# A fifth place for the weights of one expert in a hybrid decoder step

## The chip, the cores and the metric

The kernel runs on one core of a Trainium2 chip. The metric is the device time of one launch, in microseconds (us). The kernel before takes 1134.62 us, the median of three runs (1134.60 to 1137.38 us).

## The reference

One decoder layer works on 512 prompt tokens and on eight short sequences of eight tokens each, 576 rows of 1024 channels in all, in float32. It first mixes tokens (two groups of heads with states, between two RMS norms and a gated residual) and then mixes channels with a mixture of 64 small experts. The change stands in the second part:

```python
def moe(h, w_router, b_router, we_g, we_u, we_d, ws_g, ws_u, ws_d):
    s = jax.nn.sigmoid(jnp.dot(h, w_router).astype(jnp.float32))
    ...                                    # 8 of 64 experts for each row, with weights that sum to 2.5
    def step(acc, blk):
        e, tok, wt = blk
        xb = h[tok]
        hb = jax.nn.silu(xb @ we_g[e]) * (xb @ we_u[e])
        return acc.at[tok].add(wt[:, None] * (hb @ we_d[e]).astype(jnp.float32)), None
    ...
    shared = (jax.nn.silu(h @ ws_g) * (h @ ws_u)) @ ws_d
    return (routed + shared.astype(jnp.float32)).astype(h.dtype)
```

`we_g` and `we_u` are 1024x256 for each expert and `we_d` is 256x1024, so an expert is 2 MB of gate and up weights and 1 MB of down weights, 192 MB for all 64.

## The kernel before, in words

The program is written engine by engine: each engine has its own list of instructions in a fixed order, and semaphores hold one engine until another has done its part. SyncE (SP) issues nearly all loads, GpSimd (POOL) issues the gathers and scatters of rows and the small loads and stores, TensorE (PE) multiplies, VectorE (DVE) and ScalarE (ACT) do the rest.

**The mixer** fills the first 440 us or so. Its constant tables (`TABLES`: "full", "samp" and "head"), a 512-word tile `adaC` (first rows of gains, later one state) and the small buffer `cvbuf` are tensors of their own. Most else is carved out of one large tensor, `mem` (34300 words in a partition), whose pieces are reused from stage to stage.

**The experts** follow. Experts are sorted by the number of their rows. Rank r in this order has a fixed room of `CAPS[r]` quarters of a block of 128 rows, so there are `NBK` = 48 blocks; a block belongs to one to four experts, `FIRSTB[r]` and `LASTB[r]` are the first and the last block of rank r. Ranks 0, 1 and 2 are always experts 0, 1 and 2; which expert has a later rank is known only when the router is done (`ptab`, announced by `tab_ready`), and SP reads it from there (`value_load`). For block b PE does, in this order: wait for the gate and up weights that begin there (`new_gu`, L1562), multiply (`up`, L1535, 16 steps of K on the four column groups), transpose the hidden rows of block b-1 (L1546), transpose the gathered rows of block b+1 (`x_T`, L1523), find the rows of block b+3 (`find_idx`, L1510), wait for the down weights of block b-1 (`new_dn`, L1567) and multiply by them (`down`, L1558).

**The order of loads.** An expert's weights stand in one of `WSLOTS` = 4 places, rank r in place r % 4. Places 0, 1 and 3 lie in `mem` (gate and up, then down); place 2 has its gate and up half in `x_sb` and its down half in `hT`. SP issues the loads of ranks 0 to 3 at the start of the stage (L599 to L609), and then one list that is sorted when the program is built (L610):

```python
for when, is_dn, r in sorted([(LASTB[r - WSLOTS] + 0.5, 0, r) for r in range(WSLOTS, NE)] +
                             [(LASTB[r - WSLOTS] + 2.0, 1, r) for r in range(WSLOTS, NE)]):
```

The gate and up half of rank r waits until `up` has used its place for the last time (semaphore `eup`, for rank r - 4), the down half until `down` has (`edn`). SP waits in the order of the list, and all loads of SP go into one queue.

**Gathers.** For each block POOL gathers 128 rows of 4 KB from `ffn_in_rows` (L764), up to three blocks ahead (`XG` = 3), and scatters 128 rows into `expert_out_rows` (L780).
**The end.** When all scatters have landed, the eight rows of each token are read back, summed, normalised and stored (from L640 on SP, from L1640 on PE).

Of the kernel before, what the change touches and what calls it, by code (L numbers as in the profile page):

```python
# [26 lines left out]
DH = 128  # L27
CW = 4
# [3 lines left out]
NE = 64  # L32
# [3 lines left out]
FE = 256  # L36
FJ = FE // P
BLK = 128
QS = 32
NPRE = 3  # L40
# [4 lines left out]
U = 12  # L45
WSLOTS = 4
XSLOT = 2
OVSLOTS = [0, 1, 3]
XG = 3
# [25 lines left out]
def pieces(b):  # L75
# [19 lines left out]
def width(shapes):  # L95
    return sum(cells(v) for v in shapes.values())
# [9 lines left out]
def carve(region, at, shape, rows=P, dt=F32):  # L106

    n = 1
    for s in shape:
        n *= s  # L110
    if dt != F32:
        n //= 2
    v = region[0:rows, at:at + n]
    if dt != F32:
        v = v.bitcast(dt)
    if len(shape) == 2:
        v = v.rearrange("p (a b) -> p a b", a=shape[0])
# [16 lines left out]
def build(nc, A, O, K):  # L134

    ctx = ExitStack()
    with ctx:
        def sb(name, shape, dt=F32):
            return ctx.enter_context(nc.sbuf_tensor(name, shape, dt))
# [13 lines left out]
        ident = sb("c_ident", [P, P])  # L153
        tabs = {k: sb("c_" + k, [r, width(v)]) for k, (r, v) in TABLES.items()}
        cst = {}
# [22 lines left out]
        woldr = sb("woldr", [H, NCH + NB])  # L178
        cvbuf = sb("cvbuf", [P, 2 * H * NB * (CW - 1)])
        n_in = sb("n_in", [NB * H, DH])  # L180
# [7 lines left out]
        negoff, at = carve(cst["cos"], 0, [NO])  # L188
# [6 lines left out]

        adaC = sb("adaC", [P, 512])
        NM = 34300
        mem = sb("mem", [P, NM])
        ring, at = carve(mem, 0, [2, KC * 512])
# [91 lines left out]
        w2_at = e_mix  # L291
# [5 lines left out]
        tgain, yend = carve(mem, yend, [D])  # L297
        W_AT = [0, WSZ, None, w2_at]
        gu_s, e_ = carve(mem, v_at, [2, KC, FE])
# [74 lines left out]
        ADA_ROWS = [None, adaB, adaA[:, 0, :]]  # L374
        ADA_GAIN = [None, adaC[:, :], adaA[:, 1, :]]
        GAINS = [None, [(0, "g_mix_post", 0), (1, "g_mix_post", 1)],
# [71 lines left out]
        def slot(r):  # L448

            return r % WSLOTS if r < NE else OVSLOTS[(r - NE) % len(OVSLOTS)]  # L450

        def loads_of(r):

            return r // WSLOTS + 1 if r < NE else NE // WSLOTS + (r - NE) // len(OVSLOTS) + 1

        def wview(r):

            if slot(r) == XSLOT:
                return x_flat[:, 0:2 * KC * FE].rearrange("p (c n) -> p c n", c=KC), dnX
            w = mem[:, W_AT[slot(r)]:W_AT[slot(r)] + WSZ]  # L460
            gu = w[:, 0:2 * KC * FE].rearrange("p (c n) -> p c n", c=KC)
            dn = w[:, 2 * KC * FE:WSZ].rearrange("p (j d) -> p j d", j=FJ)
# [43 lines left out]
        def _(sp):  # L506
# [34 lines left out]
            for k in TABLES:  # L541
                sp.dma_start(tabs[k][:, :], K[k]).then_inc(S["ld_const"], 16)
            for i in range(7, 10):
# [45 lines left out]
            def load_gate_up(r, e):  # L589
                gu, _ = wview(r)  # L590
                src = K["w_exp"][bass.ds(e, 1)].rearrange("a p n -> (a p) n")
                sp.dma_start(gu.rearrange("p c n -> p (c n)"), src).then_inc(S[f"ld_gu{slot(r)}"], 16)

            def load_dn(r, e):
                _, dn = wview(r)
                sp.dma_start(dn, one_expert("w_exp_down", e).rearrange("(p j) d -> p j d", j=FJ)).then_inc(S[f"ld_d{slot(r)}"], 16)

# [88 lines left out]
        def _(pool):  # L686
            pool.memset(ones[:, :], 1.0).then_inc(S["sets"], 1)
            pool.memset(epsc[:, :], EPS).then_inc(S["sets"], 1)
            pool.memset(adaB, 0.0).then_inc(S["sets"], 1)
            pool.memset(adaC[:, :], 0.0).then_inc(S["sets"], 1)  # L690

# [393 lines left out]
        def _(pe):  # L1085
# [476 lines left out]
            def new_gu(b):  # L1562
                for r in range(NE):
                    if FIRSTB[r] == b:
                        pe.wait_ge(S[f"ld_gu{slot(r)}"], 16 * loads_of(r))

            def new_dn(b):  # L1567
                for r in range(NE):
                    if FIRSTB[r] == b:
                        pe.wait_ge(S[f"ld_d{slot(r)}"], 16 * loads_of(r))  # L1570

            def body(n, j, s, i):
                whole = [(slice(0, BLK), 0, NE + j)]
                pe.wait_ge(S[f"ld_gu{slot(NE + j)}"], i * 64 + 16 * loads_of(NE + j))
# [4 lines left out]
                pe.wait_ge(S[f"ld_d{slot(NE + j)}"], i * 64 + 16 * loads_of(NE + j))  # L1579
                down(n, whole)  # L1580
# [101 lines left out]
        def _(dve):  # L1682
# [67 lines left out]
            dve.wait_ge(S["cv_t"], 1)  # L1750
            cp(cvbuf[:, :], ps[7][:, 0:2 * H * 24]).then_inc(S["cv_pad"], 1)
            dve.wait_ge(S["hT_ready"], NCH + 2)
# [10 lines left out]
            for b in range(NB):  # L1763
                i = cp(qk[:, :, PADP + b * PADS:PADP + b * PADS + CW - 1],
                       cvbuf[:, :].rearrange("p (c b w) -> p c b w", c=2 * H, b=NB)[:, :, b, :])
            step(i)
# [695 lines left out]
```

## Time and profile before

| | |
|---|---|
| median of 3 runs | 1134.62 us (1134.60 to 1137.38) |
| the profiled execution | 1135.58 us, its span 1133.8 us |
| PE busy | 1094.6 us, 97% of the span |
| DVE, ACT, POOL busy | 462.9, 236.5, 135.8 us |
| granted clock of PE, mean | 0.993 |
| moved by DMA | 337.16 MB, mean 297 GB/s |

All durations below are from the one profiled execution. "PE busy" is the time in which a matmul ran. A wait is idle time of an engine that ended when another engine or a DMA was done. For the expert stage (from 487 us on) both the matmuls and the DMA engines have to be looked at, since the page shows both near 9 tenths or more there.

### The profile page before, as it was taken

The page shows a single profiled execution, that of the slowest core. Times are in us where ns is not written, and L with a number is a line of the kernel's source. Part 1 is how long each engine was busy: PE and PEld are TensorE (multiplying, and loading weights), DVE is VectorE, ACT ScalarE, POOL GpSimd, SP SyncE. Part 2 cuts the span into 40 slices and gives each one's busy share as a digit, 9 for nine tenths or more (in the row PEclk, how much of TensorE's full clock was granted, in tenths as well). Part 3 has the DMA queues.
Part 4 walks back from the last instruction along what each step waited for, and adds up shares of the span by engine and source line. Part 5 has one row for each costly group of instructions (what it writes and reads, how often), then busy time and mean ns, then how long its engine had stood idle before and what let it go on. Part 6 is the DMA issues. An engine that isn't in the chain of part 4 may idle for free.

```text
span 1133.8 us, 16922 instructions
## 1 busy us (share of the span) xinstructions
PE 1094.6 (97%) x6443; PEld 575.2 (51%) x6443; DVE 462.9 (41%) x1286; ACT 236.5 (21%) x516; POOL 135.8 (12%) x163
## 2 busy tenths in 40 slices
PE   6999999999999999999999999999999999999886
PEld 3456677777877545744443443443343444343332
DVE  2218531665456545833274233223233232331157
ACT  4131331222233133111111111111111111111111
POOL 0200000000020110112112112111112111121100
PEclk9999999999999999999999999999999999999999
DMA  9857622022170382889999999999999999999897
GB/s 371 319 208 290 225 79 75 1 84 79 49 254 1 143 263 83 344 317 345 420 422 426 421 414 423 420 400 385 420 411 355 423 404 385 423 396 365 308 416 329
DMA packets 51654, 337.16 MB, mean 297 GB/s; under 512 B 9636, under 2 KB 14088, under 8 KB 30830
## 3 DMA queue, kind: packets, MB, share of 16 engines
q1 hardware_dynamic: 33710, 287.32, 63.1%
q0 software_dynamic: 17856, 48.68, 11.7%
q8 instruction: 54, 0.88, 0.3%
q14 instruction: 34, 0.28, 0.1%
HBM read 311.30 MB, written 37.24 MB: 307 GB/s over the span
## 4 chain that ended last, share of the span: by engine, by line
PE 87%; DMA 8%; DVE 2%; ACT 1%; issue 1%; SPq 0%; DVEq 0%; POOLq 0%; ACTq 0%
PE bank L1535 27%; PE bank L1558 15%; PE bank L1231 10%; PE bank L1250 5%; DMA mem<-in_w_exp_down 4%; PE bank L1523 3%; DMA mem<-expert_out_rows 3%; PE bank L1349 3%; PE bank L1350 3%; PE bank L1144 3%; PE bank L1467 3%; PE bank L1228 3%; PE bank L1119 1%; PE bank L1546 1%; PE bank L1314 1%; PE bank L1128 1%
## 5 line engine op out<-in xcount | busy, mean ns | idle before, releaser
L1535 PE MATMUL bank<-mem 128*32 128x512 f32 (+2 forms) x1424 | 306.1, 595 | 2.9 <-DMA mem<-k_w_exp 1.4
L1535 PEld LDWEIGHTS bank<-mem 128*32 128x32 f32 (+2 forms) x1424 | 100.3, 126 | 161.1 <-issue 158.8
L1558 PE MATMUL bank<-mem 128*32 128x512 f32 (+2 forms) x712 | 156.9, 596 | 2.4 <-DMA mem<-in_w_exp_down 2.4
L2221 DVE COPY mem<-bank 128x512 f32<-128x512 f32 x48 | 33.2, 692 | 290.6 <-PE bank L1523 290.6
L1535 PE MATMUL bank<-x_sb,mem 128*32 128x512 f32 (+2 forms) x480 | 141.6, 594 | 0.0
L1231 PE MATMUL bank<-hT,mem 128*128 128x288 f32 x512 | 133.3, 409 | 1.0 <-ACT mem L909 1.0
L1231 PEld LDWEIGHTS bank<-hT,mem 128*128 128x128 f32 x512 | 93.8, 190 | 25.8 <-issue 2.4
L1039 ACT ACTIVATE mem<-bank 128x256 f32<-128x256 f32 x48 | 18.4, 384 | 317.5 <-PE bank L1546 317.3
L1558 PEld LDWEIGHTS bank<-mem 128*32 128x32 f32 (+2 forms) x712 | 48.5, 126 | 59.9 <-issue 57.7
L1558 PE MATMUL bank<-hT,mem 128*32 128x512 f32 (+2 forms) x240 | 72.8, 596 | 1.1 <-ACT mem L1039 1.1
L1535 PEld LDWEIGHTS bank<-x_sb,mem 128*32 128x32 f32 (+2 forms) x480 | 43.7, 127 | 58.2 <-issue 58.2
L2236 DVE COPY hT<-bank 128x512 f32<-128x512 f32 x48 | 33.2, 691 | 86.4 <-PE bank L1558 86.3
L764 POOL DMA_INDIRECT mem<-ffn_in_rows,idxg x32 | 33.1, 1033 | 269.5 <-DVE idxs L2217 240.4
L780 POOL DMA_INDIRECT expert_out_rows<-hT,idxs x48 | 49.1, 1022 | 116.5 <-DVE hT L2236 102.4
L1045 ACT ACTIVATE hT<-bank 128x512 f32<-128x512 f32 x48 | 28.7, 597 | 143.3 <-PE bank L1558 143.3
L1250 PE MATMUL bank<-mem 128*128 128x512 f32 x128 | 56.3, 594 | 0.0
L2179 DVE SCALAR_TENSOR_TENSOR mem<-mem,c_full 128x160 bf16<-128x160 f32 (+3 forms) x77 | 43.9, 570 | 0.3 <-issue 0.3
L1349 PE MATMUL bank<-hT,mem 128*128 128x288 f32 x128 | 42.3, 412 | 0.0
L1350 PE MATMUL bank<-hT,mem 128*128 128x288 f32 x128 | 41.5, 406 | 0.0
L1250 PEld LDWEIGHTS bank<-mem 128*128 128x128 f32 x128 | 23.8, 190 | 27.5 <-issue 27.3
L1027 ACT ACTIVATE mem<-bank 128x512 f32<-128x512 f32 x48 | 28.7, 597 | 40.2 <-PE bank L1523 40.2
L2229 DVE SCALAR_TENSOR_TENSOR mem<-mem,wtab,bank 128x128 f32<-128x128 f32 x96 | 29.4, 347 | 17.2 <-ACT mem L1033 17.2
(403 smaller groups left out, 1286.4 us busy)
## 6 DMA issues: line engine op xcount, KB each, us to landing
mem<-k_w_exp SPq DMA_DIRECT2D x48, 2048.0 KB
mem<-in_w_exp_down SPq DMA_DIRECT2D x48, 1024.0 KB
x_sb<-k_w_exp SPq DMA_DIRECT2D x16, 2048.0 KB
mem<-k_w_ada SPq DMA_DIRECT2D x8, 2048.0 KB, 9.4
hT<-in_w_exp_down SPq DMA_DIRECT2D x16, 1024.0 KB
mem<-k_w_in SPq DMA_DIRECT2D x7, 2048.0 KB, 9.5
mem<-expert_out_rows SPq DMA_DIRECT2D x6, 2048.0 KB, 16.8
mem<-k_w_head SPq DMA_DIRECT2D x4, 2048.0 KB, 18.5
```

The costliest lines, as they stand in the source:

```text
L780: pool.indirect_dma_start(y_d[:, :], bass.IndirectOffsetOnAxis(idxs[:, q:q + 1], 0), yo[:, q % 2, :], None, bounds_check=T * TOPK - 1, oob ...
L1144: i = mm(ps[t][:, :], hT[:, k, t * P:(t + 1) * P], ring[:, 0, k * 512:(k + 1) * 512], start=k == 0, stop=k == KC - 1)
L1228: i = mm(bank[0:n, 0:2 * DH], hT[:, k, c * P:c * P + n], w[:, k, 2 * DH * hf:2 * DH * (hf + 1)], start=k == 0, stop=k == KC - 1)
L1231: i = mm(bank[:, 0:TH], w[:, k, c * P:(c + 1) * P], hT[:, k, hf * TH:(hf + 1) * TH], start=k == 0, stop=k == KC - 1)
L1250: i = mm(y_half(t, hf), yT(k)[:, t * P:t * P + n], wo[:, k, hf * 512:(hf + 1) * 512], start=k == 0, stop=k == 2 * H - 1)
L1349: mm(A0[:, 0:TH], st, hT[:, k, 0:TH], start=k == 0, stop=k == KC - 1)
L1350: i = mm(A1[:, 0:TH], st, hT[:, k, TH:T], start=k == 0, stop=k == KC - 1)
L1467: i = mm(ps[bu if m else bg][:, 0:TH], gu_s[:, m, k, j * P:(j + 1) * P], hT[:, k, hf * TH:(hf + 1) * TH], start=k == 0, stop=k == KC - 1)
L1523: i = tr(ps[c // 4][:, (c % 4) * BLK:(c % 4 + 1) * BLK], xg[g][:, c * P:(c + 1) * P], ident[:, :])
L1535: i = mm(bank[sl, :], xT[:, j % 2, c * BLK + sl.start:c * BLK + sl.stop], wview(r)[0][:, c, :], start=c == 0, stop=c == KC - 1)
L1558: i = mm(ps[4 + hf][sl, :], hhT[:, k * BLK + sl.start:k * BLK + sl.stop], wview(r)[1][:, k, hf * 512:(hf + 1) * 512], start=k == 0, stop=k ...
L2179: return stt(pm, p.to_broadcast([P, NT, w]), off, iota[:, 0:w].unsqueeze(1).to_broadcast([P, NT, w]), ALU.add, ALU.is_equal)
```

## The change

The number of places goes from 4 to 5. Place 4 has its gate and up half (4096 words) behind the end of `mem`, which grows by that much, and its down half, `dn4` (2048 words), behind the last two modulation rows `bcG` in words of `mem` that were unused. Place 4 uses two semaphores that the head of the kernel had used before (`ld_a1` and `ld_a2`, which stand at 32 by then), so the counts that PE waits for come from `gu_count` and `dn_count`. The first loads now have rank 4 among them, and rank r of the sorted list waits for rank r - 5.

```diff
-WSLOTS = 4
+WSLOTS = 5
 XSLOT = 2
+XSLOT2 = 4
...
+        NEXT = 2 * KC * FE
+        mem = sb("mem", [P, NM + NEXT])
+        tabs = {"full": sb("c_full", [P, width(TABLES["full"][1])])[:, :]}
+        ext = NM
+        for k in ("samp", "head"):
+            tabs[k], ext = carve(mem, ext, [width(TABLES[k][1])], TABLES[k][0])
+        adaC, ext = carve(mem, ext, [512])
+        cvbuf, ext = carve(mem, ext, [NCVB])
...
-        W_AT = [0, WSZ, None, w2_at]
+        W_AT = [0, WSZ, None, w2_at, NM]
...
         bcG, e_ = carve(mem, e_, [2, D])
-        at += NT * D
-        assert e_ <= at
+        dn4, e_ = carve(mem, e_, [FJ, D])
+        at = max(at + NT * D, e_)
...
-            return r // WSLOTS + 1 if r < NE else NE // WSLOTS + (r - NE) // len(OVSLOTS) + 1
+            return r // WSLOTS + 1 if r < NE else len(range(slot(r), NE, WSLOTS)) + (r - NE) // len(OVSLOTS) + 1
...
+        GU_LOADED = [("ld_gu0", 0), ("ld_gu1", 0), ("ld_gu2", 0), ("ld_gu3", 0), ("ld_a1", 32)]
+        DN_LOADED = [("ld_d0", 0), ("ld_d1", 0), ("ld_d2", 0), ("ld_d3", 0), ("ld_a2", 32)]
...
-            id3 = sp.value_load(ptab[0:1, NPRE:NPRE + 1], min_val=0, max_val=NE - 1)
+            id3, id4 = [sp.value_load(ptab[0:1, r:r + 1], min_val=0, max_val=NE - 1) for r in (NPRE, NPRE + 1)]
             load_gate_up(NPRE, id3)
+            load_gate_up(NPRE + 1, id4)
             sp.wait_ge(S["gu_mm"], NSH)
             load_dn(XSLOT, XSLOT)
             load_dn(NPRE, id3)
+            load_dn(NPRE + 1, id4)
...
-    nc = bacc.Bacc("TRN2", target_bir_lowering=False, num_devices=1)
+    nc = bacc.Bacc("TRN2", target_bir_lowering=False, num_devices=1, dynamic_dma_scratch_size=8192)
```

The engines' other instructions stay as they are, but for SP's order. At the start of the expert stage, on SP, before (`k_w_exp` is gate and up, `in_w_exp_down` is down; place 2 is the one with `x_sb` and `hT`; the semaphores waited for stand in brackets):

```order
L592 DMA x_sb<-k_w_exp 128x4096 [waits st_x]
L605 TENSOR_LOAD c_full [waits tab_ready]
L605 ISA x2
L592 ISA
L592 DMA mem<-k_w_exp 128x4096
L596 DMA hT<-in_w_exp_down 128x2048 [waits gu_mm]
L596 ISA
L596 DMA mem<-in_w_exp_down 128x2048
L613 TENSOR_LOAD c_full
L613 ISA x2
L592 ISA [waits eup]
```

The same place in the changed kernel:

```order
L616 DMA x_sb<-k_w_exp 128x4096 [waits st_x]
L629 TENSOR_LOAD c_full [waits tab_ready]
L629 ISA x2
L629 TENSOR_LOAD c_full
L629 ISA x2
L616 ISA
L616 DMA mem<-k_w_exp 128x4096
L616 ISA
L616 DMA mem<-k_w_exp 128x4096
L620 DMA hT<-in_w_exp_down 128x2048 [waits gu_mm]
L620 ISA
L620 DMA mem<-in_w_exp_down 128x2048
```

A second number is read ahead of rank 3's load, and rank 4's 2 MB now stand behind rank 3's and ahead of the down halves of ranks 2 and 3; rank 4's down half follows them.

Some 70 us into the stage, on SP, before: the gate and up halves of ranks 11 and 12, and then, as the last two rows, the down halves of ranks 9 and 10.

```order
L592 ISA [waits eup]
L592 DMA mem<-k_w_exp 128x4096
L613 TENSOR_LOAD c_full
L613 ISA x2
L592 ISA [waits eup]
L592 DMA mem<-k_w_exp 128x4096
L596 ISA [waits edn]
L596 DMA mem<-in_w_exp_down 128x2048
L596 ISA [waits edn]
L596 DMA hT<-in_w_exp_down 128x2048
```

In the changed kernel: the gate and up half of rank 11, the down halves of ranks 8 and 9, and the gate and up half of rank 12, which has place 2 now.

```order
L616 ISA [waits eup]
L616 DMA mem<-k_w_exp 128x4096
L620 ISA [waits edn]
L620 DMA mem<-in_w_exp_down 128x2048
L620 ISA [waits edn]
L620 DMA mem<-in_w_exp_down 128x2048
L639 TENSOR_LOAD c_full
L639 ISA x2
L616 ISA [waits eup]
L616 DMA x_sb<-k_w_exp 128x4096
```

The down half of rank 9 waits for `down` of block 3 (the last of rank 4) in place of block 4 (the last of rank 5), and it stands ahead of rank 12's gate and up half and no longer behind it.

## Rows read from the trace of the kernel before

**Rows 1.** The page: busy time by engine, and the span in 40 slices.
```profile
PE 1094.6 (97%) x6443; PEld 575.2 (51%) x6443; DVE 462.9 (41%) x1286; ACT 236.5 (21%) x516; POOL 135.8 (12%) x163
...
DMA  9857622022170382889999999999999999999897
```

**Rows 2.** Waits of PE, 500 to 1060 us: total us, times, longest.
```profile
PE bank L1558 <- DMA mem<-in_w_exp_down: 2.4, 2, 1.4
PE bank L1535 <- DMA mem<-k_w_exp: 1.4, 1, 1.4
```

**Rows 3.** Timeline of PE at these waits: start us, us, instruction, idle time before it.
```profile
581.12 1.13 PE L1558 MATMUL bank<-mem 128*128 128x512 f32 x2 [1.42 <-DMA mem<-in_w_exp_down]
706.93 1.06 PE L1535 MATMUL bank<-mem 128*32 128x512 f32 x8 [1.38 <-DMA mem<-k_w_exp]
716.50 1.07 PE L1558 MATMUL bank<-mem 128*32 128x512 f32 x8 [1.03 <-DMA mem<-in_w_exp_down]
```

**Rows 4.** The chain of work that ended last: start us, us, what.
```profile
559.54 21.54 DMA mem<-in_w_exp_down
...
692.94 23.46 DMA mem<-in_w_exp_down
```

**Rows 5.** Stretches: us, busy time by engine, granted clock, DMA share, GB/s.
```profile
500.00:512.00 12.00, 12.00 (x55) 5.92 (x54) 2.64 (x8) 1.59 (x4) 2.34 (x2) 0.95 0.77 302
512.00:524.00 12.00, 12.00 (x58) 5.69 (x58) 3.89 (x12) 2.04 (x5) 2.04 (x2) 1.00 0.88 326
524.00:536.00 12.00, 12.00 (x63) 4.84 (x61) 3.50 (x10) 1.93 (x5) 2.01 (x2) 1.00 0.91 335
536.00:560.00 24.00, 24.00 (x219) 8.92 (x212) 6.91 (x21) 3.70 (x8) 4.03 (x4) 1.00 1.00 418
...
720.00:860.00 140.00, 140.00 (x951) 60.10 (x948) 41.04 (x117) 22.10 (x48) 23.34 (x23) 1.00 0.98 397
```

**Rows 6.** Waits of SP ahead of its loads: total us, times, longest.
```profile
SPq L592 <- PE bank L1535: 258.7, 41, 11.2
SPq L596 <- PE bank L1558: 211.8, 41, 15.0
```

**Rows 7.** Timeline of SP at the start of the stage: start us, us, load.
```profile
484.77 0.36 SPq L592 DMA_DIRECT2D mem<-k_w_exp  x1
487.34 0.33 SPq L596 DMA_DIRECT2D hT<-in_w_exp_down  x1
```

**Rows 8.** Timeline of POOL there: the gather of block 1.
```profile
484.02 1.64 POOL L764 DMA_INDIRECT mem<-ffn_in_rows,idxg  x1 [1.03 <-DVE idxs L2217]
```

**Rows 9.** Its time to landing, from a view of that line and moment alone.
```profile
DMA to landing us min/median/max: 12.0/12.0/12.0
```

**Rows 10.** The same for all 48 gathers.
```profile
DMA to landing us min/median/max: 8.0/10.6/12.3
```

**Rows 11.** The chain there: start us, us, what.
```profile
494.38 1.72 issue
...
498.05 8.63 PE bank L1535 x16
...
511.63 6.87 PE bank L1535 x16
...
523.44 7.02 PE bank L1535 x32
```

**Rows 12.** Two stretches there, columns as in rows 5.
```profile
494.30:497.70 3.40, 1.40 (x19) 1.09 (x18) 0.49 (x1) 0.49 (x1) 0.00 (x0) 1.00 1.03 417
497.70:501.20 3.50, 3.15 (x4) 1.51 (x5) 2.40 (x10) 0.38 (x2) 1.14 (x1) 0.51 1.05 442
```

**Rows 13.** SP's reading of an expert's number: ns min/median/max, first and last start.
```profile
L613 SPq TENSOR_LOAD <-c_full x60: 171/269/610, 488.2 to 1037.8; - x60
```

**Rows 14.** The page: transfers that POOL issues, KB each, us to landing.
```profile
out<-x_sb POOLq DMA_DIRECT2D x8, 256.0 KB, 6.9
```

**Rows 15.** Waits of POOL, longest in total first.
```profile
POOL mem L764 <- DVE idxs L2217: 240.4, 30, 9.9
```

More of the change, by code:

```diff
@@ L153, in build @@
         ident = sb("c_ident", [P, P])
-        tabs = {k: sb("c_" + k, [r, width(v)]) for k, (r, v) in TABLES.items()}
+        NM = 34300
+        NCVB = 2 * H * NB * (CW - 1)
+        NEXT = 2 * KC * FE
[6 more added lines that the diff above has]
+        cvbuf, ext = carve(mem, ext, [NCVB])
+        assert ext <= NM + NEXT
         cst = {}
@@ L178, in build @@
         woldr = sb("woldr", [H, NCH + NB])
-        cvbuf = sb("cvbuf", [P, 2 * H * NB * (CW - 1)])
         n_in = sb("n_in", [NB * H, DH])
@@ L193, in build @@
         assert at + NE + NO <= T
-        adaC = sb("adaC", [P, 512])
-        NM = 34300
-        mem = sb("mem", [P, NM])
         ring, at = carve(mem, 0, [2, KC * 512])
@@ L374, in build @@
         ADA_ROWS = [None, adaB, adaA[:, 0, :]]
-        ADA_GAIN = [None, adaC[:, :], adaA[:, 1, :]]
+        ADA_GAIN = [None, adaC, adaA[:, 1, :]]
         GAINS = [None, [(0, "g_mix_post", 0), (1, "g_mix_post", 1)],
@@ L459, in wview, with gu_sem, dn_sem, gu_count @@
                 return x_flat[:, 0:2 * KC * FE].rearrange("p (c n) -> p c n", c=KC), dnX
-            w = mem[:, W_AT[slot(r)]:W_AT[slot(r)] + WSZ]
-            gu = w[:, 0:2 * KC * FE].rearrange("p (c n) -> p c n", c=KC)
-            dn = w[:, 2 * KC * FE:WSZ].rearrange("p (j d) -> p j d", j=FJ)
-            return gu, dn
+            at_ = W_AT[slot(r)]
+            gu = mem[:, at_:at_ + 2 * KC * FE].rearrange("p (c n) -> p c n", c=KC)
+            if slot(r) == XSLOT2:
+                return gu, dn4
+            dn = mem[:, at_ + 2 * KC * FE:at_ + WSZ].rearrange("p (j d) -> p j d", j=FJ)
+            return gu, dn
+        GU_LOADED = [("ld_gu0", 0), ("ld_gu1", 0), ("ld_gu2", 0), ("ld_gu3", 0), ("ld_a1", 32)]
+        DN_LOADED = [("ld_d0", 0), ("ld_d1", 0), ("ld_d2", 0), ("ld_d3", 0), ("ld_a2", 32)]
+        def gu_sem(r):
+            return S[GU_LOADED[slot(r)][0]]
+        def dn_sem(r):
+            return S[DN_LOADED[slot(r)][0]]
+        def gu_count(r):
+            return GU_LOADED[slot(r)][1] + 16 * loads_of(r)
+        def dn_count(r):
+            return DN_LOADED[slot(r)][1] + 16 * loads_of(r)
         def load_down(sp, dn, d, s):
@@ L541, in _ @@
             for k in TABLES:
-                sp.dma_start(tabs[k][:, :], K[k]).then_inc(S["ld_const"], 16)
+                sp.dma_start(tabs[k], K[k]).then_inc(S["ld_const"], 16)
             for i in range(7, 10):
@@ L591, in load_gate_up @@
                 src = K["w_exp"][bass.ds(e, 1)].rearrange("a p n -> (a p) n")
-                sp.dma_start(gu.rearrange("p c n -> p (c n)"), src).then_inc(S[f"ld_gu{slot(r)}"], 16)
+                sp.dma_start(gu.rearrange("p c n -> p (c n)"), src).then_inc(gu_sem(r), 16)
             def load_dn(r, e):
                 _, dn = wview(r)
-                sp.dma_start(dn, one_expert("w_exp_down", e).rearrange("(p j) d -> p j d", j=FJ)).then_inc(S[f"ld_d{slot(r)}"], 16)
+                sp.dma_start(dn, one_expert("w_exp_down", e).rearrange("(p j) d -> p j d", j=FJ)).then_inc(dn_sem(r), 16)
             for r in range(2):
@@ L689, in _ @@
             pool.memset(adaB, 0.0).then_inc(S["sets"], 1)
-            pool.memset(adaC[:, :], 0.0).then_inc(S["sets"], 1)
+            pool.memset(adaC, 0.0).then_inc(S["sets"], 1)
             def ada_rows(g):
@@ L1564, in new_gu @@
                     if FIRSTB[r] == b:
-                        pe.wait_ge(S[f"ld_gu{slot(r)}"], 16 * loads_of(r))
+                        pe.wait_ge(gu_sem(r), gu_count(r))
             def new_dn(b):
@@ L1569, in new_dn @@
                     if FIRSTB[r] == b:
-                        pe.wait_ge(S[f"ld_d{slot(r)}"], 16 * loads_of(r))
+                        pe.wait_ge(dn_sem(r), dn_count(r))
             def body(n, j, s, i):
                 whole = [(slice(0, BLK), 0, NE + j)]
-                pe.wait_ge(S[f"ld_gu{slot(NE + j)}"], i * 64 + 16 * loads_of(NE + j))
+                pe.wait_ge(gu_sem(NE + j), i * 64 + gu_count(NE + j))
                 up(n, j, whole)
@@ L1578, in body @@
                 hh_T(n)
-                pe.wait_ge(S[f"ld_d{slot(NE + j)}"], i * 64 + 16 * loads_of(NE + j))
+                pe.wait_ge(dn_sem(NE + j), i * 64 + dn_count(NE + j))
                 down(n, whole)
@@ L1750, in _ @@
             dve.wait_ge(S["cv_t"], 1)
-            cp(cvbuf[:, :], ps[7][:, 0:2 * H * 24]).then_inc(S["cv_pad"], 1)
+            cp(cvbuf, ps[7][:, 0:2 * H * 24]).then_inc(S["cv_pad"], 1)
             dve.wait_ge(S["hT_ready"], NCH + 2)
@@ L1764, in _ @@
                 i = cp(qk[:, :, PADP + b * PADS:PADP + b * PADS + CW - 1],
-                       cvbuf[:, :].rearrange("p (c b w) -> p c b w", c=2 * H, b=NB)[:, :, b, :])
+                       cvbuf.rearrange("p (c b w) -> p c b w", c=2 * H, b=NB)[:, :, b, :])
             step(i)
```

## The prediction

> **What bounds the kernel now.** I read the page first. PE is busy for 97% of the span, and in the last half of the slices the DMA engines are too: nearly all digits there are 9 [rows 1]. So two limits stand close together in the expert stage, and the next question is which of them PE ever waits for. The list of PE's waits between 500 and 1060 us answers it: the weights of experts hold PE back three times, 2.4 us in two waits for a down half and 1.4 us in one for a gate and up half [rows 2]. The timeline puts them at 581.12 us (1.42 us), 706.93 us (1.38 us) and 716.50 us (1.03 us) [rows 3]. Together that is 3.83 us, and it is all that a better supply of weights can win in the stage's steady part, since PE works through the rest of it.
>
> Why do they come so late? The chain shows the two down halves from issue to landing: 21.54 us from 559.54 and 23.46 us from 692.94 [rows 4], for 1 MB which at 418 GB/s takes 2.5 us. So they stand in a queue behind other loads. The stretches show the queue's history [rows 5]: the DMA engines are busy for 0.77, 0.88 and 0.91 of three stretches of 12 us from 500 to 536 us, and for 1.00 of the next. Up to 536 us they had time to spare while SP waited for a place to come free; in the whole run SP waits 258.7 us ahead of gate and up halves and 211.8 us ahead of down halves, each time for PE [rows 6]. From 720 us on the share falls to 0.98 and PE no longer waits. So the weights are short by a few us for a while, after idle time that wasn't used.
>
> **The change, part by part.** *Issue one expert earlier.* Rank r waits for rank r - 5. The down half of rank 9, the one that PE waits for at 581.12, could be issued after block 3 and not after block 4. That is one block earlier, and blocks start 11.8 us apart (511.63 to 523.44) [rows 11]. But it can't land 11.8 us earlier, since the queue's bytes come first. What it wins is the idle time which the extra 3 MB fill: 12 x (0.23 + 0.12 + 0.09) = 5.3 us of full DMA [rows 5]; 3 MB take 7.5 us at 418 GB/s, so they are enough to fill it. From then on each load is up to 5.3 us earlier as long as the engines stay full. PE, without the first wait, is 1.42 us earlier at 707 us and 2.80 us earlier at 716 us, so the queue has to be ahead by 1.42, 2.80 and 3.83 us at the three places. 5.3 us covers all three, with 1.5 us to spare at the last. Value: -3.83 us. Bounds: none of it (0), if the early loads don't fill the idle time, and no more than -3.83 us.
>
> *The start of the stage.* At 484.77 SP issues the 2 MB of rank 3, and at 487.34 the down halves [rows 7]. The gather of block 1 was issued at 484.02 [rows 8] and landed 12.0 us later [rows 9], at 496.0. PE is idle for 1.72 us from 494.38 until just after that [rows 11], and then the granted clock is 0.51, the lower of its two levels (1.2 GHz), from 497.7 to 501.2 us after a stretch in which PE was busy for 1.40 of 3.40 us [rows 12]; block 1's `up` takes 8.63 us where a later one takes 7.02 [rows 11], 1.61 us more. This place costs 3.33 us now. The change puts rank 4's 2 MB between rank 3's and the down halves, and another 1 MB behind them, so the same gather shares the engines with more bytes in larger rows. The other gathers pass through full engines in 8.0 to 12.3 us [rows 10]; this one stands near the top of that already, so I take +0.5 us, a little over the 0.3 us that is left to the top. Against it works that SP reads a second number first, 0.27 us and a little more [rows 13], by which rank 3's load starts later. Bounds: -3.33 us, if the gather lands before PE wants it; and from above the whole 3 MB pass ahead of it (+7.5 us) and PE's clock stays low for another stretch (+1.6 us), +9.1 us. The down half of rank 2, now some 5 us (2 MB at 418 GB/s) further back, is wanted only after block 3's `up` at 523.44 [rows 11], more than 30 us after its issue.
>
> *Half of the descriptor scratch.* Taken as 0. POOL's longest series is nine stores of 128x4 rows around 320 us, eight of them the 256 KB ones of which one takes 6.9 us to land [rows 14], and nothing on PE waits for them; in the expert stage POOL waits for DVE's indices ahead of its gathers (240.4 us) [rows 15], and a gather is issued about two blocks, 24 us, ahead of its use while it lands in 10.6 us [rows 10]. So each could lose some 11 us unseen; if that cover were gone, each of 48 blocks would pay what is over it. The Trainium skill ("Debugging Trainium Hangs", Descriptor Overflow) says that too many descriptors for the 16 KiB scratch hang POOL's queue; no run here shows it, and it is weighed with this part's rival below.
>
> *Tables, `adaC` and `cvbuf` inside `mem`, other counts to wait for.* The same loads and instructions at other addresses, 0. The stage's end stays: the last rank in place 2 is 62 with four and with five places, so the reload of `x_sb` begins after the same block.
>
> **Sum.** The profiled execution takes 1135.58 us, its span 1133.8 us. -3.83 + 0.5 gives 1132.25 us for such an execution. The median of the runs is 0.96 us under the profiled one, so 1131.3 us.
>
> **The rivals.**
> - *The queue is not far enough ahead.* SP issues in one order: a load whose place is free stands behind one that still waits, and the share of 1.00 after 536 us [rows 5] says that a queue filled early only stays full. For it: the spare of 1.5 us is worked out from shares with two digits. Against it: SP's waits are many and none is over 15.0 us [rows 6], and all later loads keep their order. If 2 of the 3.83 us stay, 1133.1 us; in the extreme 1135.1 us.
> - *The start loses its wait.* The later start of rank 3's load lets the gather through before 494.38. Then -3.83 - 3.33: 1127.5 us. Against it: the gather would have to be 1.7 us faster while more bytes are queued.
> - *The start is lost (the other side).* Gather 1 falls behind the 3 MB of rank 4. PE stands idle for up to 7.5 us more, and the clock stays at its lower level for another stretch: 1134.62 - 3.83 + 7.5 + 1.6 = 1139.9 us. For it: this is the one gather without time to spare (0.1 us between landing and use). Against it: other gathers get through full engines within 12.3 us [rows 10]. It makes the kernel slower from a delay of 3.8 us on, without a second stretch of low clock, and by more than 0.3% from 5.6 us with one.
> - *The scratch is too small.* POOL would be held before gathers or scatters; the point is the same 11 us of cover, and if each of 48 blocks lost 0.2 us beyond it, the sum would be 1131.3 + 9.6 = 1140.9 us.
>
> **How the numbers follow.** 0.3% of 1134.62 is 3.4 us, about what a measurement of this kernel can tell from no change; the bounds are 1131.2 and 1138.0 us. The forecast has 0.60, its own range is 1129.8 to 1132.9 us and a little over half of it lies under 1131.2. The queue not far enough ahead has 0.20 (all within 0.3%), the start without its wait 0.10 (all faster), the start lost 0.08 (half of it slower, half within), the scratch 0.02 (slower). Faster: 0.34 + 0.10 = 0.44; slower: 0.06; I move 0.03 from the middle to slower, since the start is a place with no row for the changed order: 0.44, 0.47, 0.09. The range of 1127.5 to 1136.0 us holds the forecast, the second and the third case, and the near part of the lost start.
>
> **What would show it.** In the changed profile PE's waits between 500 and 1060 us should hold no wait for `k_w_exp` or `in_w_exp_down`; the DMA share should be near 1.0 from 500 to 536 us; SP's load of rank 4 should stand less than a microsecond behind that of rank 3; POOL's gathers should still land in 8 to 13 us and its stores around 320 us at the same pace. The idle time ahead of block 1's transposes (L1523 before) should be 1.7 to 2.7 us, with one stretch of low clock. I am wrong if PE still waits for weights between 560 and 720 us, if that early idle time is over 5 us or gone, or if waits at the end, behind 1060 us, have changed by more than 1 us.

## The result and the profile after

The changed kernel takes 1125.47 us (median of 4 runs, 1122.65 to 1127.06) against 1134.61 us of the kernel before (4 runs): a ratio of 0.9921, with a 95% interval of 0.9905 to 0.9937. It is 9.1 us faster. 1131.3 us was forecast, and the range ended at 1127.5 us.

The page of the profiled execution (1126.64 us), with the lines that answer to [rows 1]:

```profile
span 1124.8 us, 16922 instructions
...
PE 1094.1 (97%) x6443; PEld 575.1 (51%) x6443; DVE 462.7 (41%) x1286; ACT 236.4 (21%) x516; POOL 135.3 (12%) x163
...
DMA  9857622021170273899999999999999999999598
```

PE does the same work in a span that is 9.0 us shorter. To see where they went I cut both traces at the transposes with which a block's work on PE begins (L1523 before, L1549 after), by their start times:

| stretch | before, us | after, us | shorter by |
|---|---|---|---|
| up to block 0 | 485.30 | 485.15 | 0.15 |
| block 0 to block 2 | 21.44 | 18.39 | 3.05 |
| block 2 to block 47 | 542.32 | 536.98 | 5.34 |
| block 47 to the last instruction | 84.71 | 84.30 | 0.41 |

The row that holds block 0 to block 2 is called the start below, the next one the steady part. The last row is no effect: over all kernels below this stretch takes 83.1 to 85.1 us, whatever was changed. The 2.59 us wait for DVE after the shared expert's matmuls at the end of the kernel before has no counterpart after, but those 32 matmuls then take 15.81 us in place of 14.12, with a granted clock of 0.50 from 1064.1 to 1067.5 us.

**The steady part.** PE's waits between 500 and 1060 us of the changed kernel (total us, times, longest), which answer to [rows 2]:

```profile
PE bank L1584 <- ACT mem L1065: 1.1, 1, 1.1
```

No weight is waited for any more; this one wait is the last block's, and in the kernel before it stands just behind 1060 us. The stretches, columns as in [rows 5], and the last two as in [rows 12]:

```profile
500.00:512.00 12.00, 12.00 (x56) 5.91 (x55) 3.70 (x11) 1.85 (x4) 2.00 (x2) 1.00 1.02 429
512.00:524.00 12.00, 12.00 (x64) 5.27 (x64) 3.40 (x9) 1.85 (x4) 2.03 (x2) 1.00 1.01 427
524.00:536.00 12.00, 12.00 (x79) 4.78 (x79) 3.41 (x9) 1.85 (x4) 2.02 (x2) 1.00 1.00 417
...
494.30:497.70 3.40, 2.64 (x21) 1.77 (x22) 1.95 (x8) 0.87 (x2) 0.00 (x0) 1.00 1.00 422
497.70:501.20 3.50, 3.50 (x10) 1.54 (x9) 0.94 (x3) 0.00 (x0) 1.20 (x1) 1.00 0.97 403
```

The DMA engines, at 0.77, 0.88 and 0.91 before [rows 5], are full, as the prediction wanted. The last two rows hold the surprise: PE is busy for 2.64 of 3.40 us at the place where it was for 1.40, and behind it the granted clock is 1.00 and not 0.51.

**The start.** SP's loads and POOL's gather of block 1 there (start us, us, instruction), which answer to [rows 7] and [rows 8]:

```profile
485.14 0.89 SPq L616 DMA_DIRECT2D mem<-k_w_exp  x2
487.25 0.34 SPq L620 DMA_DIRECT2D hT<-in_w_exp_down  x1
```

```profile
483.83 1.63 POOL L790 DMA_INDIRECT mem<-ffn_in_rows,idxg  x1 [1.03 <-DVE idxs L2243]
```

The view of that line and moment gives its landing, and the chain (start us, us, what) the idle time that it ends; they answer to [rows 9] and [rows 11]:

```profile
DMA to landing us min/median/max: 10.5/10.5/10.5
```

```profile
494.30 0.14 issue
494.44 1.08 PE bank L1549 x8
...
496.38 7.11 PE bank L1561 x16
...
508.43 6.87 PE bank L1561 x16
```

The gather lands 10.5 us after its issue in place of 12.0, with 3 MB more in the queue, and PE stands idle for 0.14 us in place of 1.72. Rank 3's load is issued 1.31 us after the gather (483.83 to 485.14); before it was 0.75 us (484.02 to 484.77). This gap decides which of the two is done first, as the experiments show. Rank 3's load, on SP's queue, takes

```profile
DMA to landing us min/median/max: 9.4/9.4/9.4
```

and lands at 494.54, just behind the gather at 494.35. In the kernel before it lands at 494.59, and the gather comes 1.4 us later, at 496.02.

**A wait without its name.** 5.34 us is more than the three waits of 3.83 us. The view of [rows 2] has a third line, which [rows 2] leaves out:

```profile
PE bank L1535 <- issue: 0.8, 1, 0.8
```

By block, the kernel before is longer by 1.48 us in block 8, 0.29 in block 15, 1.02 in 17, 1.58 in 18 and 1.07 in 19, 5.44 us together; the others even out. Blocks 8, 18 and 19 hold the three waits of [rows 3]. Block 17's is this row of PE's timeline of the kernel before (the instruction's start and time, and the idle time ahead of it):

```profile
693.55 0.64 PE L1535 MATMUL bank<-mem 128*32 128x512 f32 x4 [0.81 <-issue]
```

The label says that PE waited for nothing that the profile shows. But this is the start of block 17's `up`, ahead of which PE waits for the gate and up weights of ranks 23 and 24, and in the trace rank 24's load lands at 693.46 us. In the same way rank 21's lands at 668.72 and block 15's `up` starts at 668.82; PE's idle time there is under 0.1 us and stands in no list. So five blocks were held back by weights; one of the waits had no name and one no row.

### The profile page after: what moved, and what is told of

Same layout as the page of the kernel before. It is cut to its first block, busy times and chain, and to the rows that moved or that the text cites. A ratio compares the mean times of both kernels' runs of the same rounds, so it can differ in the third digit from the quotient of the medians.

```text
span 1124.8 us, 16922 instructions
## 1 busy us (share of the span) xinstructions
PE 1094.1 (97%) x6443; PEld 575.1 (51%) x6443; DVE 462.7 (41%) x1286; ACT 236.4 (21%) x516; POOL 135.3 (12%) x163
## 4 chain that ended last, share of the span: by engine, by line
PE 91%; DMA 4%; DVE 2%; ACT 1%; issue 1%; SPq 0%; DVEq 0%; POOLq 0%; ACTq 0%
PE bank L1561 30%; PE bank L1584 15%; PE bank L1257 10%; PE bank L1276 5%; PE bank L1549 4%; DMA mem<-expert_out_rows 3%; PE bank L1375 3%; PE bank L1376 3%; PE bank L1170 3%; PE bank L1493 3%; PE bank L1254 3%; PE bank L1145 1%; PE bank L1572 1%; PE bank L1340 1%; PE bank L1154 1%; PE bank L1128 1%
## 5 line engine op out<-in xcount | busy, mean ns | idle before, releaser
L1561 PE MATMUL bank<-x_sb,mem 128*32 128x512 f32 (+2 forms) x416 | 99.3, 594 | 0.0
L1065 ACT ACTIVATE mem<-bank 128x256 f32<-128x256 f32 x48 | 18.4, 384 | 313.0 <-PE bank L1572 312.8
L1561 PEld LDWEIGHTS bank<-x_sb,mem 128*32 128x32 f32 (+2 forms) x416 | 32.2, 127 | 49.4 <-issue 49.4
L1584 PE MATMUL bank<-hT,mem 128*32 128x512 f32 (+2 forms) x208 | 51.0, 596 | 1.1 <-ACT mem L1065 1.1
## 6 DMA issues: line engine op xcount, KB each, us to landing
mem<-k_w_head SPq DMA_DIRECT2D x4, 2048.0 KB, 18.4
```

Of the source, the lines that this page charges most:

```text
L1561: i = mm(bank[sl, :], xT[:, j % 2, c * BLK + sl.start:c * BLK + sl.stop], wview(r)[0][:, c, :], start=c == 0, stop=c == KC - 1)
L1584: i = mm(ps[4 + hf][sl, :], hhT[:, k * BLK + sl.start:k * BLK + sl.stop], wview(r)[1][:, k, hf * 512:(hf + 1) * 512], start=k == 0, stop=k ...
```

## The experiments

Each ratio is to the kernel before, run on the same chip, with its 95% interval; the medians of the kernel before were 1133.4 to 1133.9 us there. "The gap" is the time from gather 1's issue to that of rank 3's load.

### The second read alone

```diff
+            sp.value_load(ptab[0:1, NPRE + 1:NPRE + 2], min_val=0, max_val=NE - 1)
             load_gate_up(NPRE, id3)
```

The kernel before with a second read whose number isn't used.

> The kernel before (four places), but SP reads a second expert's number (and drops it) ahead of rank 3's gate and up load, as the changed kernel does; rank 3's load is issued some 0.4 us later, nothing else changes. Theory A (the later issue of rank 3's load lets the gather of block 1 through before PE wants it): the idle 1.7 us ahead of block 1's transposes and the stretch of low clock behind it go, 3.2 to 3.3 us, so 1131.4 us; the three or four waits for weights between 560 and 720 us stay. Theory B (the smaller scratch or the moved memory makes the gather faster) and theory C (the gather runs faster while no down halves are beside it): 1134.6 us, the idle 1.7 us stays.

1131.83 us, 0.9975 [0.9963, 0.9986]. SP's row of rank 3's load, the gather's landing (issued at 482.85), and PE's waits from 480 to 1060 us:

```profile
484.17 0.36 SPq L592 DMA_DIRECT2D mem<-k_w_exp  x1
```

```profile
DMA to landing us min/median/max: 10.5/10.5/10.5
```

```profile
PE bank L1559 <- DMA mem<-in_w_exp_down: 2.5, 2, 1.5
PE bank L1536 <- DMA mem<-k_w_exp: 1.4, 1, 1.4
PE bank L1536 <- issue: 0.8, 1, 0.8
...
PE bank L1524 <- issue: 0.2, 1, 0.2
```

The gap is 1.32 us and the idle time 0.2 us, with no low clock behind it; block 0 to block 2 takes 18.39 us, as in the changed kernel. All weight waits stay, the one without a name too. The order of landing is that of the changed kernel too: the gather at 493.32 and rank 3's load at 493.53. So one read of a number on SP, with no fifth place and no 3 MB more, gives the whole gain at the start and nothing of the other.

### The read put back behind the load

```diff
-            id3, id4 = [sp.value_load(ptab[0:1, r:r + 1], min_val=0, max_val=NE - 1) for r in (NPRE, NPRE + 1)]
+            id3 = sp.value_load(ptab[0:1, NPRE:NPRE + 1], min_val=0, max_val=NE - 1)
             load_gate_up(NPRE, id3)
+            id4 = sp.value_load(ptab[0:1, NPRE + 1:NPRE + 2], min_val=0, max_val=NE - 1)
             load_gate_up(NPRE + 1, id4)
```

> The changed kernel with the second number read behind rank 3's load: rank 3's load at the moment of the kernel before, rank 4's about 0.5 us behind it. Theory A: the idle time ahead of block 1's transposes is back, 1.7 us and the low clock behind it, 1125.5 + 3.3 = 1128.8 us. Theories B and C: no idle time there, 1125.5 us. The steady part has no wait for weights under any of them.

1128.01 us, 0.9956 [0.9932, 0.9979]. The gap is 0.74 us again; the gather lands after 13.0 us and PE is idle for 2.7 us, the loss that the prediction had bounded from 1.7 to 2.7 us. Block 0 to block 2 takes 20.91 us; from block 2 to 47 it is 536.81 us, with no wait for weights. The two halves of the gain are separate. The stretch with the idle time and the one behind it:

```profile
494.30:497.70 3.40, 1.07 (x12) 0.94 (x14) 0.00 (x0) 0.00 (x0) 0.00 (x0) 1.00 1.01 428
497.70:501.20 3.50, 2.88 (x16) 1.40 (x17) 2.88 (x10) 0.87 (x2) 0.48 (x1) 1.00 0.97 399
```

PE is busy for even less of the first than in [rows 12], and yet the granted clock of the second is 1.00, where the kernel before had 0.51.

Rank 3's load and the gather, issued at 484.30 and 483.56, land after

```profile
DMA to landing us min/median/max: 9.5/9.5/9.5
DMA to landing us min/median/max: 13.0/13.0/13.0
```

so the gather outlasts rank 3's load by 2.7 us (493.80 to 496.54), and rank 4's 16 KB rows stand behind that load. In the two kernels below with the same gap and 8 KB rows of a down half in that place (five places without the early 3 MB, four places in the new layout) it outlasts it by 1.3 and 1.4 us. These are single executions, but they fit what the prediction worked out for larger rows, 1 us or so.

### Rank 4's load behind the down halves

```diff
             load_gate_up(NPRE, id3)
-            load_gate_up(NPRE + 1, id4)
...
             load_dn(NPRE, id3)
+            load_gate_up(NPRE + 1, id4)
```

> The changed kernel with rank 4's gate and up load moved behind the down halves of ranks 2 and 3, so that the down halves run beside the gather of block 1 as in the kernel before; both numbers are still read ahead of rank 3's load. Theory C: the gather lands later, the idle 1.7 us and the low clock are back, 1128.8 us. Theories A and B: 1125.5 us.

1126.20 us, 0.9929 [0.9902, 0.9956]. The gap is 1.31 us, the landing 10.4 us, block 0 to 2 takes 18.36 us. The gather lands at 494.10 and rank 3's load at 494.31 us. With this gap, what stands behind rank 3's load in SP's queue makes no difference to the gather, which is done before that load. The prediction's estimate by a rule of the Trainium skill ("DMA: Bandwidth & Descriptors", Queues, rings and completion order), 1 us more beside larger rows, doesn't show here: 10.5 us with 16 KB rows behind rank 3's, 10.4 with 8 KB ones. It is for a gather that outlasts rank 3's load, as where the read is put back.

### Rank 3's load much later

```diff
+            sp.wait_ge(S["gu_mm"], NSH)
             load_gate_up(NPRE, id3)
             load_gate_up(NPRE + 1, id4)
-            sp.wait_ge(S["gu_mm"], NSH)
```

Both gate and up loads, of ranks 3 and 4, now wait until the shared expert's `up` is done.

> The changed kernel with the gate and up loads of ranks 3 and 4 issued behind the wait for the shared expert's last multiplication, 2.1 us later, ahead of the down halves. Theory A: the gather of block 1, 12 us to landing with rank 3 issued 0.75 us behind it and 10.5 us with 1.3 us, lands in 7 to 9.5 us with 3.4 us; PE gains nothing by it, since block 0 ends at 494.3 us anyway, so 1125.5 us. Rival (10.5 us is the floor of a gather beside full engines, and the second number's reading time does something else): landing at 10.4 us again, 1125.5 us too. In both the steady part has no wait for weights, since the lead of a whole place is 7.5 us and 2 us of it are given up.

1126.53 us, 0.993 [0.9914, 0.9947]. The gap is 3.6 us, and the gather's landing and PE's waits from 480 to 1060 us are

```profile
DMA to landing us min/median/max: 5.8/5.8/5.8
```

```profile
PE bank L1584 <- ACT mem L1065: 1.1, 1, 1.1
PE bank L1561 <- issue: 0.7, 1, 0.7
PE bank L1561 <- DVE mem L2247: 0.6, 1, 0.6
```

A gather with the engines more to itself needs little over half the time. But with 10.5 us it was already in time, so there is nothing to win (18.05 us from block 0 to 2), and loads issued 2.2 us later bring a weight wait back, which no theory had expected: the 0.7 us at 735.67, in block 21, behind rank 29's load, which lands at 735.58. So the lead in the queue isn't boundless. 2.2 us less 0.7 us is the prediction's 1.5 us to spare, but that was worked out for 716 us and from too small a sum of waits, so the agreement is luck.

### Gather 1 ahead of the spread

Between gathers 0 and 1 POOL issues the spread of the modulation rows, 768 KB: one row of 4 KB copied to 128 partitions, and eight rows to eight partitions each. Here it comes after gather 2, in the kernel before.

```diff
-                if n == 0:
+                if n == XG - 1:
                     pool.wait_ge(S["ld_bc"], 3 * SPREAD + 16)
                     spread(pool, bcG, 5, S["ld_bc"])
```

> The kernel before with the spread of the last modulation rows (768 KB, issued by POOL between the gathers of blocks 0 and 1) moved behind the gather of block 2. Theory A in its finer form (gather 1 stands behind that spread in POOL's queue, and the spread runs slowly while rank 3's load begins): gather 1 lands within 8 us of its issue, the idle time ahead of block 1's transposes and the low clock go, 1133.9 - 3.1 = 1130.8 us. Rival (it is the sharing with rank 3's 16 KB rows alone that makes the gather slow, the spread doesn't matter): landing stays above 10 us and the idle time above 1 us, 1133.9 us.

1131.34 us, 0.9979 [0.997, 0.9989]. With a gap of 0.76 us the landing is 10.5 us, and block 0 to 2 takes 18.40 us. The time came as expected, the landing didn't: under 8 us was expected. With the spread still ahead but rank 3's load 3.6 us behind, the landing was 5.8 us, so the load has a large part in the 10.5. Both the spread and the load delay this gather; moving the spread behind it, or the load 0.55 us further back, is enough.

Over all kernels with the spread ahead of gather 1 the landing orders itself by the gap: 11.4, 11.5, 12.0 and, with rank 4's 2 MB behind rank 3's, 13.0 us at 0.74 to 0.75 us; 10.4 to 10.5 at 1.3 us (five kernels); 5.8 at 3.6 us. In the first four the gather lands 1.3 to 2.7 us behind rank 3's load, in the others ahead of it.

### Five places without the early 3 MB

```diff
+            def freed(r):
+                return LASTB[max(r - WSLOTS, 0)]
+
-            for when, is_dn, r in sorted([(LASTB[r - WSLOTS] + 0.5, 0, r) for r in range(WSLOTS, NE)] +
+            for when, is_dn, r in sorted([(freed(r) + 0.5, 0, r) for r in range(4, NE)] +
...
-                    sp.wait_ge(S["eup"], LASTB[r - WSLOTS] + 1)
+                    sp.wait_ge(S["eup"], freed(r) + 1)
...
```

Rank 4 is loaded when block 0 has used its weights, as before, and its number is read there.

> Five places, but rank 4 is loaded only behind block 0's first multiplication, at the moment when the kernel before loads it (the start of SP's list is that of before, with one number read). Theory on the steady part (a place more fills the DMA's idle time from 500 to 536 us, and that lead covers all waits for weights): rank 4 and rank 5 are issued together at 494.5 us, the DMA share is near 1.0 from 500 us on, and no wait for weights is left, 5.3 us under the kernel before. Rival (the lead comes from the 3 MB that are issued before 494 us): waits of 2 us or more between 560 and 720 us are back. The start: theories A and C 1.7 us idle and 3.3 us lost, so 1129 us in all; theory B no idle time, 1125.5 to 1126 us.

1126.73 us, 0.9931 [0.9905, 0.9956]. The stretch from 500 us and PE's waits from 480 to 1060 us:

```profile
500.00:512.00 12.00, 12.00 (x55) 5.85 (x55) 3.71 (x11) 1.85 (x4) 2.00 (x2) 1.00 1.00 422
```

```profile
PE bank L1550 <- issue: 1.2, 1, 1.2
PE bank L1585 <- ACT mem L1066: 1.1, 1, 1.1
PE bank L1562 <- DVE mem L2248: 0.6, 1, 0.6
```

Block 2 to 47 takes 536.86 us. The lead comes from the idle time behind 500 us, as the prediction had it; the 3 MB ahead of it are not needed. At the start the gap is 0.74 us and the idle time 1.2 us, this time with no low clock behind (granted clock 1.00 from 497.7 to 501.2 us), so the start takes 19.37 us, and the time is 2.3 us under the 1129 us that were expected with it.

### Four places in the new layout

```diff
-WSLOTS = 5
+WSLOTS = 4
```

with the first loads of the kernel before. Tables, `adaC`, `cvbuf` and the 8192 bytes of scratch stay as in the changed kernel.

> The changed kernel with four places again and the first loads of the kernel before: the moved memory, the tables inside it and the halved scratch stay, the fifth place and the second number read do not. Theory: addresses and scratch are worth nothing, so the time is that of before (1133.9 us in the last runs), with the waits for weights between 560 and 720 us and with the late gather of block 1 (11.4 to 13.0 us to landing, 1.2 to 2.7 us idle). Rival (the moved memory or the scratch is part of the gain): 1128 to 1131 us, with fewer waits in one of the two places.

1133.03 us, 0.9982 [0.9964, 1.0001]. All weight waits are back, the two down halves with 2.1 us, the labelled gate and up wait with 1.3 us and the unlabelled one with 0.7 us; the idle time at the start is 1.3 us with a low clock behind it. The layout and the halved scratch give and cost nothing that can be told.

### Down halves a block later

```diff
-                                         [(LASTB[r - WSLOTS] + 2.0, 1, r) for r in range(WSLOTS, NE)]):
+                                         [(LASTB[r - 4] + 2.0, 1, r) for r in range(WSLOTS, NE)]):
...
-                    sp.wait_ge(S["edn"], LASTB[r - WSLOTS] + 1)
+                    sp.wait_ge(S["edn"], LASTB[r - 4] + 1)
```

Only gate and up halves use the fifth place for an earlier issue.

> The changed kernel with down halves issued as late as with four places (rank r waits for the down of rank r - 4), gate and up halves as in the change (r - 5). The kernel before lost about 5.4 us in the steady part: waits for two down halves (1.42 and 1.03 us), for gate and up halves 1.38 us, and some 1.1 us that the list of waits does not put down to a DMA. Theory (what counts is the lead of the whole queue, since it is full from 500 us on): a down half that is issued a block later lands behind fewer bytes, the lead of the gate and up halves stays, and at most 1 us of waits is left, 1125.5 to 1126.5 us. Rival (the moment of issue of each half decides): both waits for down halves stay, 2.4 us, 1128 us.

1131.86 us, 0.9985 [0.9972, 0.9997]. I expected the lead of the queue alone to carry the down halves. It didn't. PE's waits of 480 to 1060 us, and the chain of work around the longer one:

```profile
PE bank L1584 <- DMA mem<-in_w_exp_down: 5.4, 2, 3.6
```

```profile
690.56 23.43 DMA mem<-in_w_exp_down
714.07 1.93 PE bank L1584 x8
```

The waits for down halves are longer than in the kernel before (1.8 and 3.6 us), and the load takes 23.43 us from issue to landing, as in [rows 4]. Issued a block later it stands behind further gate and up halves, of which each is 2 MB. So the fifth place pays through both: the filled idle time, and the earlier issue that each down half gets by it.

### Five places and the gather ahead of the spread

The edit of "Gather 1 ahead of the spread", in the changed kernel.

> The changed kernel with the spread of the last modulation rows moved behind the gather of block 2, as in gather_first. Theory (the spread ahead of it costs gather 1 about 1.5 us, the sharing with rank 3's and rank 4's rows the rest): gather 1 lands in 9 to 9.5 us, the idle 0.14 us ahead of block 1's transposes goes, nothing else is to be won there: the same time as the changed kernel within 0.5 us, 1125 to 1126 us. Rival (the moved spread delays gathers 2 and 3 or takes from the lead of the weights): a wait of 0.5 us or more between 495 and 760 us, 1126.5 us or more.

1130.46 us, 0.9969 [0.9956, 0.9982], slower than the changed kernel. The start is as short as in any (18.05 us from block 0 to 2), but a wait of 3.2 us for a down half appears at 566.39 us, with a low clock from 567.1 to 570.5 us behind it; block 7 takes 4.93 us more. PE's waits from 480 to 1060 us, and the stretch in which the spread now runs:

```profile
PE bank L1584 <- DMA mem<-in_w_exp_down: 3.2, 1, 3.2
```

```profile
500.00:506.00 6.00, 6.00 (x42) 3.21 (x41) 1.76 (x6) 1.25 (x3) 0.00 (x0) 1.00 1.05 294
```

The spread lands from 500.8 to 507.9 us. The DMA engines are full and move 294 GB/s; in the changed kernel they move 418 GB/s in the same 6 us. So the spread's rows take the engines' time here too, and they take it from the weights.

### The changed kernel again

> The changed kernel once more, beside the same runs of the kernel before as its variant. Both theories: 1125.5 us, 0.992 of the kernel before, no wait for weights from 500 to 1060 us and gather 1 landing in 10.3 to 10.7 us. A landing above 11.5 us would show that the early start is a matter of chance and not of the order of issue.

1125.76 us (6 runs, 1124.82 to 1126.73), 0.9928 [0.991, 0.9946]; the landing is 10.4 us, block 0 to 2 takes 18.36 us and block 2 to 47 536.86 us. Both halves of the gain are there again.

### The spread at block 32

```diff
-                if n == 0:
+            for b in range(NBK):
+                if b == 32:
                     pool.wait_ge(S["ld_bc"], 3 * SPREAD + 16)
                     spread(pool, bcG, 5, S["ld_bc"])
-            for b in range(NBK):
```

In the kernel before:

> The kernel before (four places) with the spread of the last modulation rows issued by POOL at block 32 and not at the start of the stage; with four places the DMA engines have idle time up to 536 us, where the spread was. Theory (the spread costs the gather of block 1 and nothing else, since the later lack of weights comes from places that aren't free): the start gains 3.1 us, the waits for weights between 560 and 720 us stay as they are, 1133.7 - 3.1 = 1130.6 us, as in gather_first. Rival (the spread's slow transfer takes from the lead of the weights with four places too): the waits shrink by 1.5 to 2 us as well, 1129 us.

1132.77 us, 0.9993 [0.9978, 1.0009]. Block 0 to 2 takes 18.33 us, but a new wait of 1.4 us stands ahead of the last block's `up`, which starts at 1051.84 when the last rank's gate and up load lands (1051.75), and the end takes 85.1 us. All other weight waits stay. The gain at the start shows in the trace and not in the time, whose interval has room for some of it.

In the changed kernel:

> The changed kernel with the spread at block 32. Theory (DMA engines move 294 to 350 GB/s while the spread runs and 420 otherwise; where the lead of the weights is built up this costs lead, at block 32 there is time to spare): gather 1 lands in 9.5 to 10 us, no wait for weights anywhere, and the start gains what is left there, 0.3 us: 1125.2 to 1125.7 us, the same as the changed kernel; the moved spread alone, in five_gather_first, cost 4.7 us because it ran at 500 us. Rival (any move of the spread makes POOL's gathers or scatters late): a wait of over 1 us near block 32 (about 870 us) or elsewhere, 1127 us or more.

1126.67 us, 0.9936 [0.9911, 0.996]: 18.00 us from block 0 to 2, 536.88 us from block 2 to 47, with a wait of 1.1 us at the same place, behind the same load. It is no better than the changed kernel, and no other version is.

## Why the prediction was wrong

**The step that failed: "so I take +0.5 us" at the start.** It measured -3.05 us. The prediction named the effect, "SP reads a second number first, 0.27 us and a little more, by which rank 3's load starts later", set it against 3 MB more in the queue, and let the bytes decide. The runs show the reverse. The read sets rank 3's load 0.55 us further back. With that the gather lands 0.2 us ahead of that load, in all five kernels with a gap of 1.3 us, and the bytes behind the load don't reach it: 10.5 us with 3 MB more and 10.5 us without (the second read alone), 10.4 us in another order (rank 4's load behind the down halves). With the read put back the gap is 0.74 us, the gather lands 2.5 us later, and the start is lost. The rival "the start loses its wait", with 1127.5 us and a chance of 0.10, is what happened. Its price of 3.33 us was near what was measured, and its counterargument ("would have to be 1.7 us faster while more bytes are queued") was the wrong one: the gather was 1.5 us faster, and PE's idle time fell to 0.14 us. The term for larger rows was not baseless: where the read is put back and the gather does outlast rank 3's load, it lands 1.0 us later than in the kernel before. But of the 12.0 us of that kernel's gather only the last 1.4 lay behind rank 3's load, and not "the last third". [Rows 7] and [rows 8] held the 0.75 us gap, and nothing in them said that it was the number to watch.

**A term that was mis-sized: -3.83 us for the weights.** It measured -5.34 us. The mechanism stood (idle DMA time before 536 us is filled, later loads come earlier, no weight wait is left; five places without the early 3 MB and four places in the new layout show it from both sides). The sum took the three waits with a DMA's name. It left out one of 0.81 us, whose line stood in the view of [rows 2], and block 15's 0.29 us, which stood in no list; both ended with a landing just the same. With these two it is 4.93 us; the rest is that blocks 8, 17, 18 and 19 are 0.04 to 0.21 us longer than their waits. So "all that a better supply of weights can win" was too little. The reason given was incomplete too: not only the queue's lead, also the earlier issue of each down half counts (down halves a block later).

Either error alone would have left the time inside the range, at 1127.8 or 1129.8 us; together they put it below.

**What was right.** Rank 4's load stands 0.55 us behind rank 3's; gathers land in 10.6 us at the median and 12.3 at most, as in [rows 10] (which holds the 32 of 48 gathers whose landing the trace has); the scratch, the layout and the end are worth nothing that can be told; the lead had little to spare. Of the failure signs two came: "if that early idle time is over 5 us or gone", and "if waits at the end, behind 1060 us, have changed by more than 1 us". They fell from 9.7 to 6.6 us, by 1.1 us because one wait now stands ahead of 1060 us and by the 2.59 us for DVE; the stretch as a whole is only 0.41 us shorter. One small sum was off: with 2 of the 3.83 us left the forecast would be 1133.3 and not 1133.1 us.

**What stays open.** Why the order of landing turns on so small a gap: the rows don't split the transfer by queue, and both the spread and rank 3's load have a part in it. The three landings of 11.4 to 12.0 us at a gap of 0.74 to 0.75 us, without the early 3 MB, scatter by themselves. And whether a low clock follows the idle time differs from kernel to kernel, so the loss at the start (19.37 to 21.44 us in place of 18.4) is a range and not a number: some of the 3.05 us is owed to the low clock in the one profiled execution of the kernel before.

## What to carry to other kernels

Where a short transfer has no time to spare, look at the gap between its issue and that of the next large load on another queue: half a microsecond there let the short transfer land first, and then 3 MB queued behind the load didn't matter. A read that SP had to do anyway was delay enough. Before summing the waits for loads, compare PE's idle times labelled "issue" with the landings of what its next instruction reads. And an experiment that takes one edit of a change by itself, such as a read whose number nobody uses, tells more than any sum over the trace.

## What was not expected of the hardware

- While the spread, 768 KB of rows copied to many partitions, runs, the DMA engines are at full share and move little: 210 GB/s at a share of 1.12 from 486 to 488.5 us of the kernel before, 294 GB/s at 1.05 from 500 to 506 us where it was moved there, 348 GB/s at 1.01 from 880 to 890 us of the changed kernel with the spread at block 32. With the spread gone from 486 to 488.5 us (gather 1 ahead of the spread) they move 387 GB/s at 0.94.
- A low clock behind idle time isn't decided by the length of that idle time alone. Behind 1.72 us (before) and 1.27 us (four places in the new layout) the granted clock fell to its lower level of 1.2 GHz; behind 2.7 us (the read put back) and 1.2 us (no early 3 MB) it stayed at 2.4 GHz. What decides it, no run here shows.
- A gather of 128 rows of 4 KB took 5.8 us with 3.6 us of a head start, 10.4 to 10.5 us with 1.3 us, and 11.4 to 13.0 us with 0.74 to 0.75 us.
